# An expert stage with gathered rows: dots in groups of four, up rows six places behind down rows, and a second tile's projection cut into pieces between them

### Which function is being tuned?

```python
PEER_HEADS = 8
PEER_N_KEYS = 128
PEER_QUERY_DIM = 256
PEER_TOPK = 16
...
def peer_ffn(x, w_query, sub_keys_1, sub_keys_2, expert_down, expert_up):
    f32 = jnp.float32
    B, T, D = x.shape
    H, K = PEER_HEADS, PEER_TOPK
    q = (x @ w_query).astype(f32).reshape(B, T, H, 2, PEER_QUERY_DIM // 2)
    s1 = jnp.einsum('bthd,nd->bthn', q[..., 0, :], sub_keys_1.astype(f32))
    s2 = jnp.einsum('bthd,nd->bthn', q[..., 1, :], sub_keys_2.astype(f32))
    v1, i1 = lax.top_k(s1, K)
    v2, i2 = lax.top_k(s2, K)
    cand_s = (v1[..., :, None] + v2[..., None, :]).reshape(B, T, H, K * K)
    cand_e = (i1[..., :, None] * PEER_N_KEYS + i2[..., None, :]).reshape(B, T, H, K * K)
    top_s, top_pos = lax.top_k(cand_s, K)
    experts = jnp.take_along_axis(cand_e, top_pos, axis=-1)
    g = jax.nn.softmax(top_s, axis=-1)
    n_tok = B * T
    c = math.gcd(n_tok, PEER_TOKEN_CHUNK)
    n_chunk = n_tok // c

    def expert_chunk(args):
        xt, e, gt = args
        u = expert_down[e].astype(f32)
        hdn = jax.nn.gelu(jnp.einsum('chkd,cd->chk', u, xt.astype(f32)))
        return jnp.einsum('chk,chkd->cd', gt * hdn, expert_up[e].astype(f32))

    y = lax.map(expert_chunk, (x.reshape(n_chunk, c, D), experts.reshape(n_chunk, c, H, K),
                               g.reshape(n_chunk, c, H, K)))
    return y.reshape(B, T, D).astype(x.dtype)
...
        y_nsa = o_nsa @ w_branch_nsa[layer]
        y_mla = o_mla @ w_branch_mla[layer]
        merged = jax.nn.sigmoid(gate_nsa) * y_nsa + jax.nn.sigmoid(gate_mla) * y_mla
        h = h + merged @ w_out[layer]
        h = h + peer_ffn(rms_norm(h, norm2_g[layer]), peer_w_query[layer], peer_sub_keys_1[layer],
                         peer_sub_keys_2[layer], peer_expert_down[layer], peer_expert_up[layer])
    return rms_norm(h, norm_f_g)
```

### Which lines change?

- The 16 dots of a step are treated as four groups of four: polynomial, tanh, coefficients and diagonals follow each group.
- Gathers are issued as 7 down rows, then up, down, up, down: the up row n goes out just before the down row n + 7. The up rows never use the down ring.
- The first 32 down rows use four slots; the other four down slots lie where half of the output projection's weights lie, and come in use with row 36. The up ring lies where the branch weights were.
- VectorE starts the dots after the better half of the first choice; the rest of it, the second tile's gating, and the choices of steps 1 and 2 run between dots.
- On TensorE the second tile's merge transposes and output projection, and the queries (each in three pieces), go between up rows of steps 0 and 1; later queries are asked three steps ahead and not four.
- In the last step VectorE adds one row (11) itself and not six.

ScalarE's order follows the same groups; the part left out moves its copies and exponentials accordingly.

```diff
-LAG = 5
-ADDED = (1, 3, 5, 7, 9, 11)
+FOUR = 4
+LEAD = 6
+EARLY = 2 * SLOTS
+ADDED = (11,)
...
-TAIL = STEPS * SLOTS - SLOTS - LAG
...
-def up_place(n):
...
+def dn_place(n):
+
+    if n < EARLY:
+        return n % FOUR, n // FOUR + 1
+    slot, turn = n % RING, (n - EARLY) // RING + 1
+    return slot, turn + (EARLY // FOUR if slot < FOUR else 0)
+
+
+def dn_before(n):
+
+    if n < EARLY:
+        return n - FOUR if n >= FOUR else None
+    if n < EARLY + RING:
+        return EARLY - FOUR + n % RING if n % RING < FOUR else None
+    return n - RING
...
-        ring_dn += [view(region_w, 1024 * r, 1024) for r in range(4)]
-        ring_up = view(region_w, 4096, RING, 1024)
+        ring_dn += [view(region_w, 8192 + 1024 * r, 1024) for r in range(4)]
+        ring_up = view(region_w, 0, RING, 1024)
...
-                if n >= RING:
-                    pool.wait_ge(dn_used, n - RING + 1)
-                gather(ring_dn[k % RING], dn_in[k % RING], a["expert_down"], k, s)
+                slot, before = dn_place(n)[0], dn_before(n)
+                if before is not None:
+                    pool.wait_ge(dn_used, before + 1)
+                else:
+                    if slot >= FOUR:
+                        pool.wait_ge(wo_half, 1)
+                gather(ring_dn[slot], dn_in[slot], a["expert_down"], k, s)
...
             def up(n):
                 s, k = n // SLOTS, n % SLOTS
-                low, slot, turn = up_place(n)
...
+                if n >= RING:
                     pool.wait_ge(up_used, n - RING + 1)
+                elif n in (0, FOUR):
+                    pool.wait_ge(y_mm, 6 + 2 * (n // FOUR))
                 gather(up_row(n), up_landed(n)[0], a["expert_up"], k, s)
...
-            for n in range(13):
-                if n == RING // 2:
-                    pool.wait_ge(y_mm, 6)
+            for n in range(LEAD + 1):
                 down(n)
-            pool.wait_ge(y_mm, 8)
-            for n in range(4):
-                up(n)
-                down(13 + n)
-            for n in range(17, 20):
-                down(n)
-            pool.wait_ge(wo_half, 1)
-            for n in range(4, RING):
-                up(n)
-                down(16 + n)
...
+            for n in range(STEPS * SLOTS):
+                if n == 4 * SLOTS:
...
                 up(n)
-                for _ in range(2):
-                    if done <= n + SLOTS + LAG and done < STEPS * SLOTS:
-                        down(done)
-                        done += 1
+                if n + LEAD + 1 < STEPS * SLOTS:
+                    down(n + LEAD + 1)
...
+            def gelu_tanh(s, q):
+                act.wait_ge(poly_ready, FOUR * s + q + 1)
...
             def diagonal(k, s):
-                if k == 0:
-                    act.wait_ge(cof_ready, s + 1)
+                act.wait_ge(cof_ready, FOUR * s + k // FOUR + 1)
...
+            softmax_exp(0)
             for s in range(LAST):
-                for k in range(SLOTS):
-                    if s == NH - 4 and k == SLOTS - 1:
+                for q in range(FOUR):
+                    gelu_tanh(s, q)
+                    if s == NH - 1 and q == FOUR - 1:
+                        fill_xn1()
+                    for k in range(FOUR * q, FOUR * q + FOUR):
+                        diagonal(k, s)
+                    if s == 0 and q == 0:
+                        query_copy(2)
+                        queryT_copy(2)
+                    if s == 0 and q == 2:
+                        mergedT_copy(1)
+                        softmax_exp(1)
+                    if s == 1 and q == 0:
+                        softmax_exp(2)
+                    if s == NH // 2 and q == 0:
                         scaledT_copy(1)
+                    if s == NH // 2 and q == 1:
                         back_copy()
...
+                    if s == 2 and q == 2:
+                        square_h(1)
...
+                    if q == 1 and s + 3 < STEPS:
+                        query_copy(s + 3)
+                    if q == 2 and s + 3 < STEPS:
+                        queryT_copy(s + 3)
+                    if q == 3 and 1 <= s < STEPS - 2:
+                        softmax_exp(s + 2)
...
-            AHEAD = 7
-            OWN_TURN = 27
+            AHEAD = 12
+            OWN_TURN = 32
...
             def dot(k, s):
-                dve.wait_ge(dn_in[k % RING], (2 * s + k // RING + 1) * 16)
-                row = ring_dn[k % RING]
+                if isinstance(s, int):
+                    slot, count = dn_place(s * SLOTS + k)
+                else:
+                    slot, count = k % RING, 2 * s + k // RING + 1 + (FOUR if k % RING < FOUR else -FOUR)
+                dve.wait_ge(dn_in[slot], count * 16)
+                row = ring_dn[slot]
...
-            def polynomial(s, t):
-
-                dve.wait_ge(dn_used, (s + 1) * SLOTS)
-                link(dve.tensor_copy(dots, hdn))
...
-            def coefficients(s):
...
+            def polynomial(s, q, t):
+
+                h = hdn[:, four(q)]
+                dve.wait_ge(dn_used, s * SLOTS + FOUR * (q + 1))
+                link(dve.scalar_tensor_tensor(out=gel[:, 0, four(q)], in0=h, scalar=per_token(GELU_C2, t), in1=h, op0=ALU.mult, op1=ALU.mult))
+                dve.scalar_tensor_tensor(out=gel[:, 0, four(q)], in0=gel[:, 0, four(q)], scalar=1.0, in1=h, op0=ALU.add, op1=ALU.mult).then_inc(poly_ready, 1)
+
+            def coefficients(s, q):
+
+                dve.wait_ge(tanh_ready, FOUR * s + q + 1)
+                link(dve.scalar_tensor_tensor(out=gel[:, 2, four(q)], in0=gel[:, 1, four(q)], scalar=1.0, in1=hdn[:, four(q)], op0=ALU.add, op1=ALU.mult))
+                dve.tensor_tensor(out=of_step(cof, s, four(q)), in0=gel[:, 2, four(q)], in1=of_step(soft, s, four(q)), op=ALU.mult).then_inc(cof_ready, 1)
+
+            def pick(k, s, t, soft=None):
+
+                dot(k, s)
+                if soft is not None:
+                    softmax(*soft)
+                if k == 0:
+                    if not isinstance(s, int) or s > 0:
+                        coefficients(s - 1, FOUR - 1)
+                elif k % FOUR == 0:
+                    coefficients(s, k // FOUR - 1)
+                if k % FOUR == FOUR - 1:
+                    polynomial(s, k // FOUR, t)
...
-            for _ in choose_by_eight(0):
+            for _ in choose_best(0):
                 pass
-            for n in range(2):
-                gated(1, n)
-            picking = None
+            picking = choose_rest(0)
             dve.wait_ge(xn_in, 2)
-            for s in range(2):
-                for k in range(SLOTS):
-                    dot(k, s)
...
-                        gated(1, 2 + half)
-                    if s == 0 and k == 5:
-                        softmax(0, 0)
-                        picking = choose_by_eight(1)
...
+            for k in range(SLOTS):
+                pick(k, 0, 0, (0, 0) if k == 4 else None)
+                if k < 2:
+                    gated(1, k)
+                if k in (4, 5):
+                    gated(1, k - 2)
+                if k == 3 or k == 8 or k == 11:
+                    for _ in picking:
+                        pass
+                if k == 3:
+                    picking = choose_best(1)
+                if k == 8:
+                    picking = choose_rest(1)
+                if k == 11:
+                    picking = choose(2, 0)
+                if k != 11:
+                    next(picking, None)
+                    next(picking, None)
+                if k in (0, 1, 2, 6, 7, 8, 9, 10):
+                    next(picking, None)
+            for k in range(FOUR):
+                pick(k, 1, 0, (1, 0) if k == 2 else None)
+                next(picking, None)
+                next(picking, None)
+            for _ in picking:
+                pass
+
+            def begin(s, t, picking):
...
                 for k in range(SLOTS - AHEAD):
-                    dot(k, s)
-                    if k == 0:
-                        coefficients(s - 1)
-                        softmax(s, t)
+                    pick(k, s, t)
                     next(picking, None)
+                for _ in picking:
+                    pass
 
             def turn(s, t, t_next, t_choice):
 
                 picking = choose(s + 2, t_choice)
                 next(picking)
                 for k in range(SLOTS - AHEAD, SLOTS):
...
-                polynomial(s, t)
+                    pick(k, s, t, (s + 1, t_next) if k == 7 else None)
+                    next(picking)
...
-            def query(p):
-                t, head = tile_of(p), p % NH
...
+            def query_part(p, t, head, ks):
+                if ks.start == 0:
                     pe.wait_ge(q_cp, p - 1)
-                for k in range(KC):
-                    last = mm(banks[6][:, 0:256], oTv[:, k, tok_rows[t]], wq[:, k, head * 256:(head + 1) * 256], k == 0, k == KC - 1)
-                last.then_inc(q_mm, 1)
+                    pe.wait_ge(qt_cp, p)
```

(179 more changed lines are left out.)

86 lines of the change are left out of this document (6 added, 80 removed).

### What did one profiled run look like?

How to read it: one execution, slowest core, us unless ns; L and a number is a source line. 1 busy time by engine, 2 the same in 40 slices (tenths; PEclk the granted TensorE clock), 3 DMA queues, 4 the chain that set the end, 5 groups by cost and what they waited for, 6 DMA issues and landing times.

```text
span 880.2 us, 9232 instructions
## 1 busy us (share of the span) xinstructions
PE 761.7 (87%) x2510; PEld 399.1 (45%) x2510; DVE 561.4 (64%) x1476; ACT 169.5 (19%) x534; POOL 582.2 (66%) x720
## 2 busy tenths in 40 slices
PE   7999999999998879788878888787878788777786
PEld 5988678756553424243424333342424342222232
DVE  2554556328999676776767666676676676765434
ACT  1234333210032020203112030203020202112010
POOL 7885532006777777777777777777677777777760
PEclk9999999999999999999999999999999999999999
DMA  9955370486999999999999999999999999999995
GB/s 286 220 151 216 126 281 1 138 340 213 401 405 385 409 409 409 409 410 409 409 410 409 409 409 410 410 409 409 410 410 410 410 410 410 410 409 411 409 410 230
DMA packets 103732, 308.96 MB, mean 351 GB/s; under 512 B 22672, under 2 KB 27536, under 8 KB 103696
## 3 DMA queue, kind: packets, MB, share of 16 engines
q0 software_dynamic: 73792, 268.48, 76.9%
q1 hardware_dynamic: 24768, 39.91, 13.3%
q10 hardware_dynamic: 5136, 0.15, 0.4%
HBM read 306.93 MB, written 1.05 MB: 350 GB/s over the span
## 4 chain that ended last, share of the span: by engine, by line
DMA 29%; POOL 25%; PE 24%; issue 11%; DVE 9%; ACTq 1%; ACT 0%; POOLq 0%; SPq 0%; DVEq 0%
DMA region_w<-in_expert_up,chosen 20%; PE bank L1499 19%; POOL region_w L627 18%; DMA region_w<-in_expert_down,chosen 4%; POOL gates L627 3%; PE xn_ps L1499 3%; DMA gates<-in_expert_up,chosen 2%; DVE region_w L1355 2%; PE bank L1502 1%; POOL pool_bd L627 1%; POOL dn_spare L627 1%; ACTq L711 1%; DMA pool_bd<-in_expert_down,chosen 1%; DVE gates L1355 1%; DMA dn_spare<-in_expert_down,chosen 1%
## 5 line engine op out<-in xcount | busy, mean ns | idle before, releaser
L1499 PE MATMUL bank<-region_w,pool_bd 128*128 128x512 f32 (+2 forms) x1004 | 472.5, 598 | 102.5 <-DMA region_w<-in_expert_up,chosen 98.3
L1499 PEld LDWEIGHTS bank<-region_w,pool_bd 128*128 128x128 f32 x1004 | 174.0, 189 | 372.9 <-issue 299.9
L627 POOL DMA_INDIRECT region_w<-in_expert_up,chosen x250 | 237.6, 951 | 82.3 <-issue 59.5
L1355 DVE CUSTOM_DVE_ANT_0 region_w<-xn_ps,region_w 128x1024 f32<-128x1024 f32 x128 | 156.5, 1224 | 101.1 <-DMA region_w<-in_expert_down,chosen 100.7
L627 POOL DMA_INDIRECT region_w<-in_expert_down,chosen x128 | 121.1, 946 | 40.4 <-issue 35.4
L1355 DVE CUSTOM_DVE_ANT_0 gates<-xn_ps,gates 128x1024 f32<-128x1024 f32 x64 | 78.1, 1223 | 37.4 <-DMA gates<-in_expert_down,chosen 35.3
L873 ACT ACTIVATE pool_bd<-ident,pool_bd 128x128 f32<-128x128 f32 x250 | 78.4, 389 | 79.8 <-PE bank L1499 59.4
L627 POOL DMA_INDIRECT gates<-in_expert_down,chosen x64 | 60.4, 944 | 23.5 <-issue 18.0
L693 ACT ACTIVATE pool_bd<-bank 128x256 f32<-128x256 f32 (+3 forms) x49 | 19.0, 389 | 267.6 <-PE bank L1499 243.6
L1499 PE MATMUL bank<-region_q,oT 128*128 (+1 forms) x240 | 54.2, 379 | 0.0
L1355 DVE CUSTOM_DVE_ANT_0 dn_spare<-xn_ps,dn_spare 128x1024 f32<-128x1024 f32 x32 | 39.2, 1223 | 23.5 <-DMA dn_spare<-in_expert_down,chosen 23.4
(11 more groups left out here) (283 smaller groups left out, 799.3 us busy)
## 6 DMA issues: line engine op xcount, KB each, us to landing
region_q<-in_w_in SPq DMA_DIRECT2D x4, 2048.0 KB, 8.5
region_q<-in_w_query SPq DMA_DIRECT2D x1, 6144.0 KB, 22.6
region_w<-in_expert_up,chosen POOLq DMA_INDIRECT x250, 14.8
region_w<-in_w_out SPq DMA_DIRECT2D x1, 3072.0 KB, 20.8
x_sb<-in_x SPq DMA_DIRECT2D x4, 512.0 KB, 4.2
region_q<-in_w_in SPq DMA_DIRECT2D x2, 1024.0 KB, 11.6
region_q<-in_w_in SPq DMA_DIRECT2D x16, 128.0 KB, 3.1
region_w<-in_wb_nsa SPq DMA_DIRECT2D x1, 2048.0 KB, 13.6
```

Of the source, the lines that this page charges most:

```text
L627: pool.indirect_dma_start(out=row, out_offset=None, in_=table, in_offset=bass.IndirectOffsetOnAxis(ap=of_slot(chosen, s, k), axis=0)).then ...
L1355: dve.tensor_tensor_reduce(out=row, in0=xn_ps[:, :], in1=row, scale=1.0, scalar=0.0, op0=ALU.mult, op1=ALU.add, accum_out=hdn[:, k:k + 1]) ...
L1499: return pe.matmul(out_, lhsT, rhs, start=start, stop=stop)
```

### How long did it take before?

| | us |
|---|---|
| time, median of 3 (lowest to highest) | 882.0 (881.5 to 883.5) |
| the profiled execution's own time | 881.99 |
| its span, first to last instruction | 880.2 |
| busy: TensorE | 761.7 (87%) |
| busy: GpSimd | 582.2 (66%) |
| busy: VectorE | 561.4 (64%) |
| busy: ScalarE | 169.5 (19%) |
| bytes moved | 308.96 MB, of which gathers 268.48 MB |
| mean granted TensorE clock | 0.999 of full speed |

### Did it help?

The kernel now needs 2.5% more time.

| | before | after |
|---|---|---|
| time, median (lowest to highest), 8 runs each | 881.75 us (880.78 to 883.5) | 904.01 us (902.5 to 905.46) |
| ratio, 95% interval | 1 | 1.0251 (1.024 to 1.0263) |
| span of the profiled execution | 880.2 us | 902.5 us |
| busy, TensorE | 761.7 us (87%) | 771.6 us (85%) |
| busy, VectorE | 561.4 us (64%) | 578.8 us (64%) |

The kernel became 2.5% slower, 22.3 us. The prediction had the direction, but its 888 us and its upper bound of 897 us are both too low.

What follows compares the result with a forecast made beforehand. The prediction took the expert stage to be bound by its 512 row gathers, with stretch from 300 us and end unchanged. At the start 4 + 2 = 6 us more gave 888 us, range 881 to 897.

Steps and rivals of the forecast that it cites:

- The gathers bound the stage, and from 300 us on nothing changes: Expert stage from 300 us: bound by 512 row gathers at 410 GB/s, same bytes moved, so no change.
- The end does not change: After the last up row lands at 868.84 us: 11.4 us of arithmetic kept, added TensorE rows at most about 1 us.
- The start decides, and little can be won there: Start of the expert stage: 374 GB/s between 210 and 220 us before, only 0.9 us lost against 410.
- Four slots and the choice between the first dots cost 3 rows by 224 us, 4 us: First dots: fifth down row waits for dot 0, choosing holds back row 8; about 3 rows less, 4 us.
- VectorE's work is 2.7 us per pair of rows against 2.56 us for gathering it, another 2 us: First twenty rows: dots, choices, gatings and group arithmetic take VectorE 2.7 us each against 2.56 us per gathered pair; 2 us more.
- the 6 us: Start of the expert stage: predicted total loss, 4 us for slots and choice plus 2 us for VectorE's work.

### Why the prediction had the direction right and the size wrong

The main cause of the 22.3 us: in the first two steps VectorE, in the middle of its dots, waits for a tanh or an exponential on ScalarE that stands in program order behind copies of products which TensorE computes between later up rows. VectorE stood still four times before 304 us, for 5.63, 3.15, 5.21 and 7.21 us, and with only four down slots the gathers stopped with it. With ScalarE's tanh and exponentials put ahead of those copies, and nothing else changed, 904.01 us became 888.43 us: 15.6 of the 22.3 us. With eight down slots from the first row instead (room for them was made by reading half of the second projection's weights twice, at the same amount of work), it became 892.89 us; with both, 885.19 us; and with the first choice also finished before the first dot, 881.98 us, the time of the kernel before (ratio 0.9999, interval 0.9989 to 1.0008). These three together are the whole loss, and they overlap: the first two give back 15.6 and 11.1 us alone, 18.8 us together.

- "The gathers bound the stage, and from 300 us on nothing changes": nearly right. From 320 us on both kernels move 409 GB/s. After, VectorE still waits for the tanh there, 77.7 us in 13 long waits, up to 7.1 us each, and it costs nothing: with the tanh ahead of the copies the rate there is the same 409 GB/s. That eight slots in use are the reason is argued, not shown. Only between 300 and 320 us does the last of the four standstills show, with 315 GB/s against 409 before.
- "The end does not change": right. From the landing of the last up row to the end it is 11.4 us before and 11.0 us after, with five more rows weighed by TensorE.
- "The start decides, and little can be won there": the first half is right. Over 205 to 320 us the DMA moves 389 GB/s before and 312 after, which is 21.6 us of gathering. How much could be won was counted over 10 us alone (0.9 us); over the whole stretch the kernel before is 21 GB/s under 410, or 5.9 us of gathering, and no run here is faster than the kernel before by more than the noise.
- "Four slots and the choice between the first dots cost 3 rows by 224 us, 4 us": right. From 200 to 224 us the DMA moved 264 GB/s before and 186 after; that is 3.6 rows or 4.6 us. Up to 230 us it is 6.1 us: the changed kernel moved 237 and 296 GB/s in the slices from 210 and 220 us, 173 and 114 below 410, against 36 and 0 before, and (173 + 114 - 36) x 10 / 410 = 6.1. The choice's own share, with the slots and the order mended, is 885.19 - 881.98 = 3.2 us. Moved alone to where it was before, it gives back only 1.7 us: with four slots full and no dot done, the next gather waits 3.69 us for the first dot.
- "VectorE's work is 2.7 us per pair of rows against 2.56 us for gathering it, another 2 us": this is the step that failed. (Twenty rows at 0.14 us are 2.8 us, not 2.) It added up VectorE's work and took VectorE to be busy all the time, so that a wait of VectorE for ScalarE stood in the sum at nothing. The work was no limit: with eight slots, the new order on ScalarE and the first choice done first, the groups' arithmetic and the other choices stay between the dots, and the kernel takes the 882 us of before. What cost the time was a wait. Before, the coefficients come once per step, and no wait of VectorE for ScalarE shows between 205 and 320 us; after, they come four times per step, each is a place at which VectorE can stand, and three of these waits and one for an exponential in a choice made 21.2 us. The new order of ScalarE's instructions is part of the diff and no term of the sum. The run that changes only this order puts its price at 15.6 us.
- That 888 us is nearly what the kernel takes once the waits for ScalarE are gone (888.43 us) is in part luck: 4 of the 6 us stand for a cost that was there, the other 2 for one that was not. What is left there, 6.3 us above the kernel before, is given back by eight slots and by the first choice ahead of the dots.
- The products that TensorE computes between the up rows were not the cause by their amount: with 10 of 16 products of the output projection left out (8.6 us of TensorE's time) the kernel took 903.69 us, and the run that took 888.43 us had all of them between the same rows. What counted is their place: ScalarE's copies wait for them, and the tanh stood behind the copies.

That four slots are few is also a matter of latency; this is argued, and no run separates it. The first gather took 4.55 us from the start of its issue to its landing, against 1.28 us per row once many are under way (start us, us, what, from the chain of waits after):

```profile
204.84 4.55 DMA gates<-in_expert_down,chosen
```

The Trainium skill (DMA: Bandwidth & Descriptors, Anatomy of one DMA) gives for one DMA issued from GpSimd a fixed 2.0 us plus the bytes at 436 GB/s, an estimate of 3.2 us for 0.5 MB. The trace is 1.4 us above it; 1.14 us are the issuing instruction itself, and from its end to the landing it is 3.4 us.

What stays open: how far the half-speed stretches of TensorE (below) lengthened the first standstill. They are gone where the tanh goes first. By an estimate from the clocks of 226 to 230 us (0.50 and 0.66) TensorE lost 1.7 us of work there, at most that much of the 5.63 us. For the fourth, the run with less projection speaks against it: its clock fell in the same places, TensorE had caught up and waited for up rows before the standstill, and that still lasted 7.0 us.

### What carries over to other kernels?

When a dependence is cut finer (four groups per step and not one), look, for each new wait, at what stands ahead of its producer in that engine's program order, and what those instructions wait for in turn; the sum of the work says nothing on it. Here that order alone was worth 15.6 us. Put short links of a chain ahead of copies that wait for a slower engine. And buffers hide a standstill only as far as free slots let the fixed order of issue run on: eight slots in place of four hid two standstills of four. Count slots and lead together, above all at the start, where few slots are free.

### What did the runs show of the hardware?

TensorE's granted clock fell to half, 1.2 GHz, twice in the changed kernel, around the end of an idle time. TensorE had waited 3.62 us until 224.83 us, and its clock was still 0.99 of full speed from 224 to 226 us; it waited 4.41 us until 268.08 us, and the clock was already 0.73 from 266 to 268 us. These slices follow (columns as in the stretches, the clock is the last but two):

```profile
226.00:228.00 2.00, 2.00 (x4) 0.97 (x3) 1.97 (x7) 0.00 (x0) 1.49 (x2) 0.50 0.87 258
...
268.00:270.00 2.00, 1.92 (x3) 0.89 (x4) 1.97 (x7) 0.90 (x4) 1.47 (x2) 0.50 0.95 313
270.00:272.00 2.00, 2.00 (x4) 0.96 (x3) 1.90 (x7) 0.00 (x0) 1.62 (x2) 0.50 0.92 320
```

One up row took 3.78 us there and 1.88 us at full clock:

```profile
261.79 1.88 PE L1510 MATMUL bank<-region_w,pool_bd 128*128 128x512 f32 x4
268.08 3.78 PE L1510 MATMUL bank<-region_w,pool_bd 128*128 128x512 f32 x4 [4.41 <-ACT pool_bd L863]
```

Not every such wait has this price, and its length alone does not tell which has. With the tanh ahead of the copies TensorE waited 3.50 us until 223.69 us, and the clock stayed at 1.00 in the slices behind it. With less of the projection it waited 3.43 us until 224.39 us, and the clock was 0.50 from 224 to 226 us; with only the first choice moved it waited no more than 2.48 us until 223.36 us, and the clock fell as well. The Trainium skill (TensorE: Matmul & The Clock Gate, Part 1) names 1.2 and 2.4 GHz as the only two levels, the lower one after idleness, and says that the point at which the clock rises varies from run to run. The traces agree with the two levels, if a slice of 0.66 or 0.73 holds some of both; of the rise no run here shows a spread, since each run has one trace.

The half clock did not slow the gathers by itself. In that last run the clock was 0.59 and 0.55 in the slices from 224 to 228 us, and the DMA moved 391 and 406 GB/s there. In the changed kernel it moved 258 GB/s from 226 to 228 us, where the gatherer had stopped for 1.59 us before 224.38 us.

A gather that is not issued in time is hardly made up for. Where it waits for no other engine, the gatherer needs 1.24 us from one issue to the next, 0.94 us busy and 0.30 us idle, and the data of a row take 1.28 us at 410 GB/s:

```profile
219.36 0.94 POOL L634 DMA_INDIRECT region_w<-in_expert_up,chosen  x1 [0.30 <-issue]
220.61 0.94 POOL L634 DMA_INDIRECT pool_bd<-in_expert_down,chosen  x1 [0.30 <-issue]
```
